# Queries and gates of an input projection: two 256-column matmuls on the same weights become one of 512 columns

### What does this kernel compute?

```python
xn = rmsnorm(h, norm_g)
z = xn @ w_in                                   # 272 x 2048 @ 2048 x 16384
hy_in, hy_gate, fn_in, fn_gate, qkv, na_gate, merge = jnp.split(z, idx, axis=-1)
...
y_a = hyena_mixer(u, x1, x2, kf, skip) * jax.nn.silu(hy_gate)
y_b = fourier_mixer(fn_in) * jax.nn.silu(fn_gate)
q, k, v = jnp.split(qkv, 3, axis=-1)
y_c = neighborhood_attention(q, k, v, rpb, meta_bias) * jax.nn.silu(na_gate)
g_a, g_b, g_c = jnp.split(jax.nn.sigmoid(merge), N_BRANCH, axis=-1)
m = g_a * (y_a @ w_a) + g_b * (y_b @ w_b) + g_c * (y_c @ w_c)
return h + m @ w_out
```

### What does the change do?

For q and the three gates a new function `both_half` replaces `proj_half`: the high and low tokens, now halves of one tile `xn`, move in one matmul of 2 x 256 columns over the high weights into a whole PSUM bank, and the low weights take the high tokens as before into the first half of that bank. ScalarE copies the second half of the bank to `gsum` (a part of `prod`), and VectorE adds the first half to it; that add frees the bank. The queries are then rounded and split out of `gsum` at step 4 (`queries_high`, `queries_low`), and the gates' tanh and product are done out of `gsum` at steps 0, 14 and 18 (`gate_curve`) and right ahead of their use (`gate_ready`). The gated Fourier product moves from step 19 to step 0 of the next chunk, and the attention's from step 17 to 18. Not shown are the tuple `GATES` of the three names and three new semaphores (`curve_done`, `qhi_done`, `qlo_done`).

```diff
     xn_at = at[0]
-    xn_hi = place("xn_hi", [128, KT, L], F32R)
-    xn_lo = place("xn_lo", [128, KT, L], F32R)
+    xn = place("xn", [128, 2, KT, L], F32R)
+    xn_hi, xn_lo = xn[:, 0, :, :], xn[:, 1, :, :]
     w_hi = place("w_hi", [128, 2, 2, 4 * CC], F32R)
...
     prod = place("prod", [128, 3, 2, CC])
+    gsum = prod[:, 2, :, :]
 
...
 
+            def both_half(w, bank, half, nt):
+                pe.wait_ge(lo_done, 2 * w + nt + 1)
+                for k in range(8):
+                    cols = slice(128 * k, 128 * k + 128)
+                    kx = 8 * half + k
+                    mm(ps[:, bank + nt, :].rearrange("p (a n) -> p a n", a=2), w_hi[:, w % 2, nt, cols], xn[:, :, kx, NM:L],
+                       start=half == 0 and k == 0, stop=False)
+                    last = mm(ps[:, bank + nt, 0:NG], w_lo[:, w % 4, nt, cols], xn_hi[:, kx, NM:L], start=False,
+                              stop=half == 1 and k == 7)
+                last.then_inc(half_used, 1)
+
             def proj_half(w, bank, half, p0, nt):
...
             first_slabs()
-            proj_half(2, 2, 0, NM, 0)
+            both_half(2, 2, 0, 0)
             pe.wait_ge(mlp_red, 3)
-            proj_half(2, 2, 0, NM, 1)
+            both_half(2, 2, 0, 1)
             pe.wait_ge(hid_done, 1)
...
             make_h4(0, 1)
-            proj_half(3, 2, 1, NM, 0)
+            both_half(3, 2, 1, 0)
             far_lags(0)
-            proj_half(3, 2, 1, NM, 1)
+            both_half(3, 2, 1, 1)
             pe.wait_ge(proj_read, 1)
...
                         proj_half(EARLY, 0, 0, 0, 1)
+                    elif name in GATES or name == "q":
+                        for nt in range(2):
+                            both_half(slab_of(c, t), 2 * (t // 2 % 2), t % 2, nt)
                     else:
...
                         pe.wait_ge(k_done, 2 * c + 2)
+                        pe.wait_ge(qlo_done, c + 1)
                         scores(0)
...
                 src = ps[:, bank:bank + 2, 0:L]
-                src16 = ps[:, bank:bank + 2, 0:NG]
                 if name in ("u", "x1", "x2"):
...
                 elif name == "q":
-
-                    for hh in range(HC):
-                        r = slice(64 * (hh % 2), 64 * (hh % 2) + 64)
-                        ins = A(q_two[r, hh, :].rearrange("p (r n) -> p r n", r=4),
-                                ps[r, bank + hh // 2, 0:NG].rearrange("p (r n) -> p r n", r=4)[:, :, ::-1], ACT.Copy, scale=0.125)
+                    act.wait_ge(yb_done, c + 1)
+                    ins = A(gsum, ps[:, bank:bank + 2, NG:2 * NG], ACT.Copy)
                 elif name == "k":
...
                     if name == "hgate":
-                        act.wait_ge(s_mm, c * HC + HC)
-                    ins = A(gate[:, :, :], src16, ACT.Tanh, scale=0.5)
+                        act.wait_ge(ylo_done, c * 4 + 4)
+                    ins = A(gsum, ps[:, bank:bank + 2, NG:2 * NG], ACT.Copy)
                 ins.then_inc(a_ev, 1)
+
+            def queries_high(c):
+                act.wait_ge(proj_read, blocks_read(c, "q"))
+                for hh in range(HC):
+                    r = slice(64 * (hh % 2), 64 * (hh % 2) + 64)
+                    ins = A(q_two[r, hh, :].rearrange("p (r n) -> p r n", r=4),
+                            gsum[r, hh // 2, :].rearrange("p (r n) -> p r n", r=4)[:, :, ::-1], ACT.Copy, scale=0.125)
+                ins.then_inc(qhi_done, 1)
+
+            def gate_curve(c, name):
+                act.wait_ge(proj_read, blocks_read(c, name))
+                if name == "hgate":
+                    act.wait_ge(s_mm, c * HC + HC)
+                A(gate[:, :, :], gsum, ACT.Tanh, scale=0.5).then_inc(curve_done, 1)
 
...
                     split(slab_of(c, t) + 2, 0)
+                    if t == 0:
+                        gate_curve(c - 1, "fgate")
+                    if t == 4:
+                        queries_high(c)
+                    if t == 14:
+                        gate_curve(c, "hgate")
+                    if t == 18:
+                        gate_curve(c, "ngate")
                     filter_step(c, t, 1)
...
                 src = ps[:, bank:bank + 2, 0:L]
-                src16 = ps[:, bank:bank + 2, 0:NG]
                 if name == "v":
...
                     ins = tap(2, 1, slice(p0, L - 1), slice(1, L - p0))
-                elif name == "q":
-                    for hh in range(HC):
-                        r, other = (slice(64 * ((hh + n) % 2), 64 * ((hh + n) % 2) + 64) for n in range(2))
-                        ins = V.scalar_tensor_tensor(q_two[other, hh, :].rearrange("p (r n) -> p r n", r=4),
-                                                     ps[r, bank + hh // 2, 0:NG].rearrange("p (r n) -> p r n", r=4)[:, :, ::-1], 0.125,
-                                                     q_two[r, hh, :].rearrange("p (r n) -> p r n", r=4).bitcast(F32),
-                                                     ALU.mult, ALU.subtract)
                 elif name == "k":
...
 
-                    ins = V.scalar_tensor_tensor(gate[:, :, :], gate[:, :, :], 1.0, src16, ALU.add, ALU.mult)
+                    ins = V.tensor_tensor(gsum, gsum, ps[:, bank:bank + 2, 0:NG], ALU.add)
                 ins.then_inc(proj_read, 1)
+
+            def queries_low(c):
+                dve.wait_ge(qhi_done, c + 1)
+                for hh in range(HC):
+                    r, other = (slice(64 * ((hh + n) % 2), 64 * ((hh + n) % 2) + 64) for n in range(2))
+                    ins = V.scalar_tensor_tensor(q_two[other, hh, :].rearrange("p (r n) -> p r n", r=4),
+                                                 gsum[r, hh // 2, :].rearrange("p (r n) -> p r n", r=4)[:, :, ::-1], 0.125,
+                                                 q_two[r, hh, :].rearrange("p (r n) -> p r n", r=4).bitcast(F32),
+                                                 ALU.mult, ALU.subtract)
+                ins.then_inc(qlo_done, 1)
+
+            def gate_ready(n):
+                dve.wait_ge(curve_done, n)
+                link(V.scalar_tensor_tensor(gate[:, :, :], gate[:, :, :], 1.0, gsum, ALU.add, ALU.mult))
 
...
 
-            def fourier_gated(f, gate_read):
+            def fourier_gated(f):
+                gate_ready(3 * f + 1)
                 dve.wait_ge(n2_mm, f + 1)
...
                     dve.wait_ge(y_written, f * 48)
-                dve.wait_ge(proj_read, gate_read)
                 V.scalar_tensor_tensor(ystage[:, :, :], ps[:, 4, :].rearrange("p (i n) -> p i n", i=2), 0.5,
...
                         channels_low(0, True)
-                    if t == 1 and c == 0:
-                        fourier_gated(0, 2)
+                    if t == (0 if c else 1):
+                        fourier_gated(c)
                     if t == 6:
...
                         fold(x1)
+                    if t == 4:
+                        queries_low(c)
                     if t in (4, 12):
...
                         link(V.tensor_tensor(u[:, :, NM:L], u[:, :, NM:L], x2[:, :, NM:L], ALU.mult))
+                        gate_ready(3 * c + 2)
                         dve.wait_ge(y_written, c * 48 + 16)
...
                         channels_low(c + 1, t == 17)
-                    if t == 17:
+                    if t == 18:
+                        gate_ready(3 * c + 3)
                         dve.wait_ge(y_written, c * 48 + 32)
-                        dve.wait_ge(proj_read, blocks_read(c, "ngate"))
                         V.scalar_tensor_tensor(ystage[:, :, :], o[:, :, :], 0.5, gate[:, :, :], ALU.mult, ALU.mult).then_inc(yc_done, 1)
-                    if t == 19 and c < LAST:
-                        fourier_gated(c + 1, blocks_read(c, "fgate"))
                     if t == 18 and c == LAST:
```

More of the change, by code:

```diff
@@ L81 @@
 LAST = CH - 1
+GATES = ("hgate", "ngate", "fgate")
 def slab_of(c, t):
@@ L422, in build @@
         yc_done = sem("yc_done")
+        curve_done = sem("curve_done")
+        qhi_done = sem("qhi_done")
+        qlo_done = sem("qlo_done")
         y_written = sem("y_written")
```

### What did one profiled run look like?

The page is one execution under the profiler, slowest core; times in us unless marked ns, Lnnn a source line. Parts: engine busy times, 40 slices in busy tenths (PEclk is TensorE's granted clock), DMA queues, the critical chain, the costliest instruction groups (busy, mean ns, idle before and its releaser), DMA issues.

```text
span 1089.1 us, 16761 instructions
## 1 busy us (share of the span) xinstructions
PE 1069.9 (98%) x6896; PEld 977.6 (90%) x6896; DVE 774.2 (71%) x1190; ACT 542.1 (50%) x779; POOL 67.2 (6%) x104
## 2 busy tenths in 40 slices
PE   5999999999999999999999999999999999999997
PEld 5999999999999999999999888888888888888885
DVE  7888888798987889877888875554555545454654
ACT  6664564454555455545465554444434444434443
POOL 5130000300003000021000000000000000000000
PEclk9999999999999999999999999999999999999999
DMA  9764344654446544355444665555555555557652
GB/s 356 261 197 141 136 155 140 207 169 152 155 131 208 174 156 155 122 199 194 156 155 136 244 220 193 193 190 194 193 181 194 191 196 179 193 195 286 208 192 112
DMA packets 30747, 201.73 MB, mean 185 GB/s; under 512 B 3888, under 2 KB 4304, under 8 KB 7984
## 3 DMA queue, kind: packets, MB, share of 16 engines
q1 hardware_dynamic: 25264, 180.34, 48.2%
q0 software_dynamic: 5264, 19.80, 5.7%
q10 hardware_dynamic: 144, 0.52, 0.1%
HBM read 195.41 MB, written 5.24 MB: 184 GB/s over the span
## 4 chain that ended last, share of the span: by engine, by line
PE 93%; DVE 4%; ACT 1%; DMA 1%; issue 1%; SPq 0%; ACTq 0%
PE ps L592 29%; PE ps L593 29%; PE ps L594 29%; DVE w_lo L1357 1%; PE ps L699 1%; PE ps L749 1%; DMA xin<-x 1%; PE ps L597 1%; PE ps L620 1%; PE ps L715 0%; PE ps L741 0%; PE ps L740 0%; PE ps L751 0%; PE ps L956 0%; PE ps L635 0%
## 5 line engine op out<-in xcount | busy, mean ns | idle before, releaser
L1357 DVE TENSOR_TENSOR w_lo<-raw,w_hi 128x1024 fp32r<-128x1024 f32 (+1 forms) x338 | 411.5, 1233 | 235.9 <-ACT w_hi L1014 234.3
L1014 ACT ACTIVATE w_hi<-raw 128x1024 fp32r<-128x1024 f32 x334 | 348.0, 1056 | 343.5 <-PE ps L594 341.9
L592 PE MATMUL ps<-xn_hi,w_hi 128*128 128x272 f32 (+2 forms) x1280 | 368.1, 288 | 0.5 <-DVE w_lo L1357 0.4
L594 PE MATMUL ps<-xn_hi,w_lo 128*128 128x272 f32 (+2 forms) x1280 | 365.1, 285 | 0.0
L593 PE MATMUL ps<-xn_lo,w_hi 128*128 128x272 f32 (+2 forms) x1280 | 364.8, 285 | 0.0
L592 PEld LDWEIGHTS ps<-xn_hi,w_hi 128*128 128x128 f32 x1280 | 241.5, 189 | 3.0 <-DVE xn_lo L1412 0.7
L593 PEld LDWEIGHTS ps<-xn_lo,w_hi 128*128 128x128 f32 x1280 | 241.4, 189 | 0.7
L594 PEld LDWEIGHTS ps<-xn_hi,w_lo 128*128 128x128 f32 x1280 | 241.5, 189 | 0.0
L592 PE MATMUL ps<-w_hi,xg_hi 128*128 128x512 f32 x352 | 137.2, 390 | 0.0
L594 PE MATMUL ps<-w_hi,xg_lo 128*128 128x512 f32 x352 | 137.0, 389 | 0.0
L593 PE MATMUL ps<-w_lo,xg_hi 128*128 128x512 f32 x352 | 136.9, 389 | 0.0
(11 more groups left out here) (288 smaller groups left out, 1240.3 us busy)
## 6 DMA issues: line engine op xcount, KB each, us to landing
raw<-w_stream SPq DMA_DIRECT2D x167, 1024.0 KB, 5.0
branch_y<-ystage POOLq DMA_DIRECT2D x12, 256.0 KB, 3.7
y_raw<-branch_y POOLq DMA_DIRECT2D x3, 1024.0 KB, 7.5
xin<-x SPq DMA_DIRECT2D x2, 1024.0 KB, 5.9
w4s<-w POOLq DMA_DIRECT2D x16, 128.0 KB, 4.7
absd<-decay POOLq DMA_DIRECT2D x8, 256.0 KB, 5.3
h<-x POOLq DMA_DIRECT2D x2, 1024.0 KB, 8.4
rows_t<-rpb POOLq DMA_DIRECT2D x8, 219.0 KB, 4.8
```

The lines of the kernel that those rows point to most:

```text
L592: mm(out_ap, a_hi, b_hi, start=first, stop=False)
L594: return mm(out_ap, a_lo, b_hi, start=False, stop=last)
L1014: A(w_hi[:, w % 2, part, :], raw[:, w % 4, 1024 * part:1024 * part + 1024], ACT.Copy).then_inc(hi_done, 1)
L1357: return V.tensor_tensor(dst, src, hi.bitcast(F32), ALU.subtract)
```

### What were the times without the change?

| what | value |
|---|---|
| measured time, median of 3 | 1091.1 us |
| the profiled execution's own time, and its span | 1091.13 us, 1089.1 us |
| TensorE matmul (PE) busy | 1069.9 us, 98% |
| weight load (PEld) busy | 977.6 us, 90%, beside PE |
| VectorE (DVE) busy | 774.2 us, 71% |
| ScalarE (ACT) busy | 542.1 us, 50% |
| chain that ended last | PE 93%, DVE 4%, ACT 1%, DMA 1% |
| PE's waits for other engines | 7.3 us for a first load, 3.7 us for the first square, 0.5 us at the inverse transform, 0.4 us for a `w_lo` |
| granted TensorE clock | 0.999 of full speed |

### What was expected?

TensorE, 98% busy with a chain of waits 93% matmuls, was taken as the bound; 512 joined matmuls would save 5 us or nothing, some 3 us was taken, giving 1088.0 us, range 1085.0 to 1092.0 us.

### Did it help?

About level: a run takes 0.28% more time than it did.

The changed kernel took 1094.21 us, the median of 9 runs (1093.44 to 1094.80), against 1090.94 us before; the ratio is 1.0028, with a 95% interval of 1.0019 to 1.0036. It became 3.3 us slower. The profiled execution took 1093.83 us with a span of 1092.0 us, 2.9 us more than the span before.

What follows compares the result with a forecast made beforehand.

Steps and rivals of the forecast that it cites:

- A pair of matmuls: Projection of q and gates: joined matmul plus one takes 0.345 us against 0.355, 5 us over 512, or nothing; some 3 taken.
- The work behind the queries: Step 4: queries' 1.72 us on VectorE move behind an add, a ScalarE turn and the next split; estimated slip 2 us.
- The scores: Behind step 4: low keys end at 246.64 us, first scores start at 249.75 us; about 1 us left after the slip.
- The added work: One copy and one add per block on ScalarE and VectorE, idle 50% and 29%; off the path unless a buffer comes late.
- The slower side: Slow pitch per column, seam cost, and step 4 slack used up, 1 us in each of four chunks: about 1095 us; slower 0.14.
- a joined matmul without gain: Projection's pitch stays slow per column because of where the tokens lie: joined matmul takes 0.236 us and nothing is gained.
- a cost at the seam: In the joined matmul, two segments of tokens cost something where they meet; no separate size given.

### Why was the prediction wrong?

The prediction was 1088.0 us, faster; the kernel took 1094.21 us, 3.3 us more than before. The main cause is the order of two instructions on ScalarE at step 4 of each chunk: the rounding of the queries, which waits for VectorE's add, stands between the two halves of a weight copy that VectorE waits for. With the rounding behind both halves, and everything else of the change kept, the kernel took 1090.87 us, as before the change (ratio 0.9999, 0.9990 to 1.0008). That it didn't become faster even so has a second cause: smaller losses, most of them from the gates' moved work, are about as large as the gain of the joined matmuls.

- **A pair of matmuls was to cost 0.010 us or nothing less than three, in all some 3 us.** About right, a little too large. A pair took 0.350 us and three matmuls 0.355 us, so 512 times 0.005 us is 2.6 us; with the joined matmuls alone in the kernel before, which leaves the product of high weights and low tokens out of the sums, the time fell by 2.1 us, to 1089.04 us. The Trainium skill, on the page "TensorE: Matmul & The Clock Gate", section "Back-to-back issue gap", gives an isolated matmul at the full clock a gap of its columns over 2.4 GHz and 2.5 ns; by that, 512 matmuls fewer are an estimated 1.3 us. The trace shows about twice as much, for matmuls that follow each other without a break, so the measured 0.005 us decides.

- **The work behind the queries was to slip by an estimated 2 us.** Near, but too small: in the second chunk the low keys ended at 249.20 us instead of 246.64 us, 2.56 us later. Of it 0.69 us is the added add, and 1.72 us is idle time of VectorE between the two halves of a weight subtraction. It waited for ScalarE's second half copy, ScalarE was rounding queries for 1.70 us, and ahead of that it had stood idle 2.07 us for VectorE's add. The Trainium skill says, on the same page, section "Architectural detail: the array is 16× 32×32, not 1× 128×128", that ScalarE and VectorE take their instructions strictly in order; the trace agrees, as ScalarE stood idle those 2.07 us with the weight copy behind the instruction that waited.

- **The scores were taken for the place that this slip reaches, with about 1 us left there.** This is the step that failed. The slack was measured at one place where TensorE takes something from VectorE, and the others were left out. The scores did start in time, at 249.81 us. But TensorE lost 0.27 and 0.22 us at the starts of steps 7 and 8, where the low weights came late: for step 7 they had been done 2.62 us ahead of their use, less than the slip once TensorE itself ran some 0.2 us earlier. And it lost most at the values. VectorE waited 1.65 us for the scores before the change, and from there on it had no slack: it finished copying the values at 256.92 us, and TensorE took them up at 256.98 us. A slip of 2.56 us less those 1.65 us leaves 0.91 us, and the copy of the values did end 0.87 us late, at 257.79 us. TensorE lost 0.50 to 0.58 us at this place in each chunk and, in three chunks, the 0.49 us at the low weights; 3.7 us in all, more than the matmuls gave.

- **The added work was held to be off the path, on engines that are idle 29% and 50% of the time.** The added instructions by themselves are not what made the kernel slower: with the other order all of them still run, and the 3.3 us are gone. But the work isn't free either. With q as before and the gates changed, the kernel took 1091.53 us, no measurable difference. Side by side with the kernel before, its TensorE loses 0.65 us at the start of the second stage (the later half of the kernel), in the second chunk 0.5 us at the folded input and 0.35 us at the values, 0.3 us at the first Fourier matmuls over the positions and 0.1 us at the values of the first chunk: 1.9 us, about what 24 slabs gain at some 0.08 us each. At the second stage the attention's gating, moved one step later, stands ahead of a subtraction that TensorE waits for; before, that subtraction ended 0.11 us ahead of its matmul. At the folded input a weight subtraction took 1.94 us instead of 1.23 us beside work of GpSimd that the moved Fourier product delays; that this work slows it is likely and not tested.

- **The slower side was named, with 1 us lost in each chunk and about 1095 us.** A loss behind step 4 in every chunk did come, 0.50 us in the first and 1.07 us in each of the others, at the low weights and the values and not at the scores. Its other two parts, a joined matmul without gain and a cost at the seam, didn't. So the mechanism was half right, that its 1095 us lies near the measured time is in part luck, and it got too small a chance, 0.14, because the slack was read at one place only.

The first chunk differs from the others. Before the change VectorE waited 2.93 us for the scores there, and 1.65 us in the others. With q alone changed the kernel took 1093.16 us, 2.0 us more than before, and in its first chunk VectorE still waited 0.27 us, so TensorE had the values in time. With the gates changed too, a gate product of 0.68 us more stands ahead in that chunk, the low keys end 3.27 us late, and the wait for the values is there in all four.

### What carries over to other kernels?

Where an engine is near its limit, follow a slip of a helper engine to every place where the bound engine takes something from it, and not to one. The slack at such a place is how long the result lay ready there, and the helper's waits on the way that the slip can use up: here the 1.65 us for TensorE's scores counted, and the 0.70 and 0.26 us for ScalarE did not, as ScalarE came later by as much as VectorE. When an engine works in program order, put an instruction that waits for its partner behind the work that the partner needs from it next; here that order alone was worth 3.3 us. And measure what a matmul saves apart from its new evictions, as the two were of the same size here.

### What wasn't expected

The waits that the profile puts down to TensorE are less than what it lost: 1.6 us for the values over four chunks, where the side by side timelines show 2.2 us, and none for the 0.49 us ahead of it in each of three chunks. That loss lies in starts that follow each other after 0.29 us instead of 0.13 us while the records show no idle time, so two timelines laid side by side say more than the list of waits.

A wide matmul is a little cheaper than two narrow ones of the same columns on the same weights: a pair of 512 and 256 columns took 0.350 us, three of 256 took 0.355 us. And moving the columns from two places of a tile, 256 each, cost nothing that shows: the joined matmul was followed after 0.23 us by the next, like those of 512 adjoining columns in the later half, 0.227 us apart.
